# Cached rope keys stored transposed on the host and loaded straight into the key table, with a new table of steps

**Profiler page.** How to read it: one execution, slowest core, us unless ns; L and a number is a source line. 1 busy time by engine, 2 the same in 40 slices (tenths; PEclk the granted TensorE clock), 3 DMA queues, 4 the chain that set the end, 5 groups by cost and what they waited for, 6 DMA issues and landing times.

```text
span 1406.6 us, 34911 instructions; the slowest of 8 cores (1395.3 to 1406.6 us)
## 1 busy us (share of the span) xinstructions
PE 1241.1 (88%) x11700; PEld 962.5 (68%) x11700; DVE 643.6 (46%) x1302; ACT 852.8 (61%) x1830; POOL 238.9 (17%) x251
## 2 busy tenths in 40 slices
PE   3477776774889999999999999999999999999977
PEld 1356563653677877787777877777877777777656
DVE  3245556533545556457445544446334334361222
ACT  3177775461636556668686768686766767656522
POOL 3112110221003203201220122001310221003103
PEclk9999997997989999999999999999999999999999
DMA  7958889989666575554553644244535543258895
GB/s 207 165 97 148 111 123 153 193 194 148 136 177 196 187 225 160 161 173 159 162 160 115 197 140 153 82 151 142 174 108 165 161 136 113 82 174 275 204 284 188
DMA packets 100090, 227.79 MB, mean 162 GB/s; under 512 B 40656, under 2 KB 47440, under 8 KB 99920
## 3 DMA queue, kind: packets, MB, share of 16 engines
q1 hardware_dynamic: 75056, 203.36, 48.8%
q0 software_dynamic: 24864, 22.20, 13.3%
HBM read 235.99 MB, written 28.52 MB: 188 GB/s over the span
## 4 chain that ended last, share of the span: by engine, by line
PE 73%; DMA 13%; DVE 4%; ACT 4%; issue 4%; SPq 1%; POOL 0%; DVEq 0%; ACTq 0%; POOLq 0%
PE bank L812 16%; PE bank L793 14%; DMA wr<-wff_bf 8%; PE bank L713 8%; PE bank L696 7%; PE bank L697 7%; PE bankM L533 3%; PE bankM L546 2%; DMA stg_in<-w_in 2%; PE bankM L617 2%; PE bankM L619 2%; DMA krc<-ckr 2%; DMA x<-xp_all 1%; PE bankM L514 1%; PE bank L743 1%
## 5 line engine op out<-in xcount | busy, mean ns | idle before, releaser
L1048 ACT ACTIVATE PT<-bank 128x512 bf16<-128x512 f32 x576 | 335.8, 595 | 116.7 <-PE bank L697 76.8
L812 PE MATMUL bank<-wr,hid 128*128 128x256 bf16 x2072 | 259.9, 278 | 32.6 <-DMA wr<-wff_bf 31.4
L793 PE MATMUL bank<-xn2T,wr 128*128 128x256 bf16 x2048 | 248.3, 275 | 17.2 <-DMA wr<-wff_bf 14.7
L1562 POOL TENSOR_TENSOR hid<-rl 128x512 bf16<-128x512 f32 (+1 forms) x144 | 154.6, 1076 | 593.7 <-ACT rl L1087 523.6
L713 PEld LDWEIGHTS bank<-V,PT 128*128 128x128 bf16 x2176 | 167.0, 98 | 119.6 <-issue 2.6
L812 PEld LDWEIGHTS bank<-wr,hid 128*128 128x128 bf16 x2072 | 200.2, 100 | 62.5 <-issue 34.9
L793 PEld LDWEIGHTS bank<-xn2T,wr 128*128 128x128 bf16 x2048 | 196.7, 99 | 45.3 <-issue 20.5
L713 PE MATMUL bank<-V,PT 128*128 128x129 bf16 x2176 | 210.6, 220 | 0.8 <-ACT PT L1048 0.8
L696 PE MATMUL bank<-qlatT,KT 128*128 128x512 bf16 x544 | 207.0, 380 | 0.7 <-ACT PT L1048 0.5
L697 PE MATMUL bank<-qrT,krT 128*128 128x512 bf16 x544 | 206.9, 380 | 0.0
L1087 ACT ACTIVATE rl<-bank 128x512 f32<-128x512 f32 x128 | 76.5, 598 | 115.7 <-PE bank L793 114.5
(11 more groups left out here) (190 smaller groups left out, 1802.7 us busy)
## 6 DMA issues: line engine op xcount, KB each, us to landing
wr<-wff_bf SPq DMA_DIRECT2D x259, 512.0 KB, 4.4
x_in<-xp_all SPq DMA_DIRECT2D x33, 512.0 KB, 6.0
wff_bf<-w_ffn POOLq DMA_DIRECT2D x16, 1024.0 KB, 16.1
wt<-wff_bf SPq DMA_DIRECT2D x29, 512.0 KB, 9.3
x<-xp_all SPq DMA_DIRECT2D x16, 512.0 KB, 5.9
y_own<-ff_sb SPq DMA_DIRECT2D x16, 512.0 KB, 4.1
stg_in<-w_in SPq DMA_DIRECT2D x8, 720.0 KB, 5.7
V<-cckv POOLq DMA_DIRECT2D x16, 256.0 KB, 6.2
```

What stands on the lines that cost most here:

```text
L793: ins = pe.matmul(out[:, f2 * n:(f2 + 1) * n], w[:, ch, f2 * 128:(f2 + 1) * 128], t.xn2T[:, ch, 0:n], start=ch == 0, stop=ch == 7)
L812: ins = pe.matmul(out[:, tt * 256:(tt + 1) * 256], t.hid[:, fc, tt * 128:(tt + 1) * 128], w[:, fc % 8, :], start=fc == 0 and tt == 0, stop ...
L1048: act.activation(t.PT[u % 3][:, 0:n], src, AF.Exp, scale=ATTN_SCALE).then_inc(s["s_P"], 1)
L1562: pool.tensor_tensor(t.hid[:, 2 * i:2 * i + 2, 0:n], r, r, ALU.mult).then_inc(s["s_hid"], 1)
```

**Timings so far.**

| | us |
|---|---|
| median of 3 runs | 1407.79 (1404.03 to 1475.75) |
| the profiled execution's own time | 1408.17 |
| its span on the slowest core | 1406.6 |
| spans of the 8 cores | 1395.3 to 1406.6 |
| TensorE (PE) busy | 1241.1 (88%) |
| ScalarE (ACT) busy | 852.8 (61%) |
| VectorE (DVE) busy | 643.6 (46%) |
| GpSimd (POOL) busy | 238.9 (17%) |

**Computes.**

```python
def mla_attend(q_lat, q_rope, ckv, krope, mask):
    s = (jnp.einsum('bqhr,bkr->bhqk', q_lat, ckv).astype(jnp.float32)
         + jnp.einsum('bqhe,bke->bhqk', q_rope, krope).astype(jnp.float32)) * ATTN_SCALE
    ...
    p = jax.nn.softmax(s, axis=-1).astype(ckv.dtype)
    return jnp.einsum('bhqk,bkr->bqhr', p, ckv)

# sample streams, with ckv_past (PAST_LEN, 128) and krope_past (PAST_LEN, 32)
ckv_all = jnp.concatenate([ckv_past, ckv_new], axis=1)
krope_all = jnp.concatenate([krope_past, krope_new], axis=1)
o_lat = mla_attend(q_lat, q_rope, ckv_all, krope_all, None)

# then, for all streams
x = x + rms_norm(mix, g_post_mix)
hid = jax.nn.relu(jnp.einsum('btd,df->btf', rms_norm(x, g_pre_mlp), w_up))
ff = jnp.einsum('btf,fd->btd', jnp.square(hid), w_down)
```

**Modification.** The host lays out each quarter of the cached rope keys as 32 rows of 1024 (block-major, then the key within the block). GpSimd's queue loads them with conversion straight into krT, at the place of the quarter in the ring of three that V uses. The rope transposes, their copies, the buffer krc, their use of a score bank and two semaphores are gone; the score step takes krT at the ring of three and waits for the load itself. The sample queries' rope part gets a buffer of its own, since it had lain where the ring now reaches. The table of steps is another one.

```diff
     elif _t == "k":
         SUSE["k", _g, _i] = len(SFREE)
         SFREE.append(("s_ktc", 4 * _g + _i + 1))
-        SFREE.append(("s_krtc", 4 * _g + _i + 1))
...
 PLAN = (
-    "aaaaaaaaaaaaaaaaaaaaafaafffffffafbfafffabbbabbabfacffffbffafaafcfbfbaf",
-    "ffccfaffffaabaaabfbcbaffafafbfcaabaababaafaffbffbbfffbfafbbxfbf",
+    "aaaaaaaaaaaaaaaaaaaaafaaffafaafffffffafbfbabbbabcbcbfafffaffffffabbaafcf",
+    "afffbcabcfffffbafffbaafafcaabbaaaababfaaccfffabffffbfbfbafbbaf",
...
-    t.ckr = din("ckr", [4, SEQ, 32])
+    t.ckr = din("ckr", [4, 4, 32, 1024])
-    t.qrT_s = t.krT[:, 1024:2048].rearrange("p (h t) -> p h t", h=8)
+    t.qrT_s = sb("qrT_s", [128, 8, 128], BF16)
-    t.krc = nc.alloc_sbuf_tensor_at("krc", [128, 3, 8, 32], BF16, offset=s1 - 1536)
@@ TensorE, step k
-            _, sk = score_bank(use + 1)
-            pe.wait_ge(s[f"d_kc{n % 3}"], 16 * (n // 3 + 1))
-            for j in range(8):
-                ins = pe.transpose(sk[0:32, j * 128:(j + 1) * 128], t.krc[:, n % 3, j, :], t.ident_bf[:])
-            ins.then_inc(s["s_krtr"], 1)
@@ TensorE, step u
                 pe.wait_ge(s["s_ktc"], 4 * st + i // 4 + 1)
-                pe.wait_ge(s["s_krtc"], 4 * st + i // 4 + 1)
+                n = 4 * st + i // 4
+                pe.wait_ge(s[f"d_kc{n % 3}"], 16 * (n // 3 + 1))
...
+                kr = sample_blocks(st, i, quarter_place)[e] * 128
                 pe.matmul(sc[:, e * 256:(e + 1) * 256], t.KT[:, ks], t.qlatT_s[:, :, toks], start=True, stop=False)
-                ins = pe.matmul(sc[:, e * 256:(e + 1) * 256], t.krT[:, ks], t.qrT_s[:, :, toks], start=False, stop=True)
+                ins = pe.matmul(sc[:, e * 256:(e + 1) * 256], t.krT[:, kr:kr + 128], t.qrT_s[:, :, toks], start=False, stop=True)
@@ ScalarE
-        if tok == "k":
-            n = 4 * st + i
-            act.wait_ge(s["s_krtr"], n + 1)
-            use = SUSE["k", st, i] + 1
-            k0 = 128 * score_place(n)
-            act.copy(t.krT[0:32, k0:k0 + 1024], bank_bf[S0 + use % 2][0:32, :]).then_inc(s["s_krtc"], 1)
@@ GpSimd
+        pool.wait_ge(s["s_memset"], 1)
         cache_load(0)
+        rope_load(0)
         cache_load(1)
+        rope_load(1)
         cache_load(2)
+        rope_load(2)
...
-        pool.dma_start(out=t.krc[:, n % 3, :, :], in_=t.ckr[st].rearrange("(q p b) r -> q p b r", q=4, p=128)[i]).then_inc(s[f"d_kc{n % 3}"], 16)
+    def rope_load(n):
+        k0 = 128 * quarter_place(n)
+        pool.dma_start(out=t.krT[0:32, k0:k0 + 1024], in_=t.ckr[n // 4, n % 4]).then_inc(s[f"d_kc{n % 3}"], 16)
...
                 cache_load(n + 3)
+                rope_load(n + 3)
@@ host
-            ... ckr=np.ascontiguousarray(cache_krope[ss]),
+            ... ckr=np.ascontiguousarray(cache_krope[ss].reshape(4, 4, 128, 8, 32).transpose(0, 1, 4, 3, 2).reshape(4, 4, 32, 1024)),
```

More of the change, by code:

```diff
@@ L148 @@
-    "mmfwwfmwmwmffwmmwmwmffmmmwmfwmwwwmfmwwwbfbwffwffffffwffffbbwffwffwffwbffwffwfbwfbfwffwffbwfbfwffwffbwbffwwfwffwfbwffwbwb"
-    "wffwwbfwwwwffffbffffffbf",
-    "mwmmmmmwmwmwwwwwmwwwwmmmwwwmwmmwmwwwwwwwwwwwwwwwwwwwwwwwwwwwwwwwwwwwwwwwwwwwwwwwwwwwwwww",
+    "aaaaaaaaaaaaaaaaaaaaafaaffafafffffffafbfbabbbabcbcbfafffaffffffabbaafcf",
+    "afffbcabcfffffbafffbaafafcaabbaaaababfaaccfffabffffbfbfbafbbaf",
+    "fffbffffffffbfbfbbaabbaaafaxffafaffffaaffafaf",
+    "bfabaffaabaafabfbaaffxfbbfbbamabfabaafaxbbaabbfaabxaffaffmmffmfbffafffabaaf",
@@ new lines @@
+    "mfxfmfmbmfmbmabfbmmmaxmf",
+    "mmammaamfmmmmamfffmffxmfabbfmxbbaabaxbaambmbmmmbaawaxbbabbafwf",
+    "aawabawamaabxaaawwfmmwabfammbfmmmmxmwwawbbbababxbwbaamffbwmbawmxaaaffafwabaabfbawabmffwmmffaf",
+    "abwbawamawmawbfxfmafmfmwabawwmwmamwwwmwmwwbxbffwbwffbwwbwwbfamaafmfwwbawwbamaawwfmawwabbbbfaawwbwwmmfawwawwfabawafawbbaa"
+    "bwbfbwbf",
+    "fmfwmbbffwmffbwfafmamwfammbbwmfabfwmfafbwmbfaafmabwabaaawmaffaawfaawaawbwmmwwbfafwafmwmwwf",
+    "maambaawwfmmwwwfmfamwwffbwmmaamwfwmffbfwwmbbwfwfwbbfbwbbffwmabwwwbawbfmafwwmwfmmwwwfaawfafaawffaabwaaffbafbf",
@@ new lines @@
+    "awabawmaammmawmffbwmmbamwfmfawfmfbabfwffbwffmwfafwfbbwfbafwamfwffwbbafaawababffwwbaaawbbffaaffwwbwaaffamfwaabawmamf",
+    "mawwbambfwamfwfmmaffwfmmfwffmwmmfwmffbwbffbwwwbbwbffwambfaawmwbbfwawaafmbwawfmbwmmaffwaawffwwwfaafwbfbbaaffaafbwffaff",
+    "ambmffwffbmwffamwfmaafmwmmmfwffmwmffwffmwfafbbawbffwbfbfwfbfawbfambfwfmamfbmaafwafwwfafabbwawabwbaffawwffafwfawwf",
+    "abbwaawbafwmammwmafammfwfmmwfmwfwfbmfwbbwwfbfwfmwffbbwwaawbffmmwafwwffwmbfabafwmmfwwfawfafbwaffawfabfawffaabafbfbwaffbwf"
@@ new lines @@
+    "fbawfaaffafwaff",
+    "mffmwmmffmafbfwamaffmmmffwfmfmwffmwffbbbffwaffbwmffabmbfbwfaafabwffmmfbaaffwafabwfbwffabwffbawfaafbawfwfaaffafbbafwafwaf",
+    "afmwfwbmffmfwmffmwffwffmwafwaffmmmwafbafwmffbwbffwwmwbffbbbwwfmaaafwafmwaffwaffwbafmbmbffwwfbmfbaawfafabawfwfwbwaffwaffw"
+    "ffabaffwffbaff",
+    "affmwffmwffmamffwfabfwffbmfwmffawfafwaffaffaafmmmffwmffbbffwffbwfbffbwfbfmwmfafwmaffawwfbbwwfwawafbfabwawfbfwwaawbffaamf"
+    "fmbmfwwfbaafbabaff",
+    "fmfwmwffbmfmfmfamafwfamfmfmwmwfwffwmamffmwwfmmffmbfbwwffwwbwfbffwabffwbfwfbfwbwbaffaawwwwffaaafafwaffbaffabwffabbffwffaw"
@@ L151 @@
+    "fbaffwfafwffbwffwaaffaf",
+    "afbfwmmfmbfafwffawffmawfmfmfawffbbwbffwffwffbbffbwffmbbffwffwmfbfmwfbbwfwwabffmwwwffafaffaabafaawfwmbfafwffaawffaaffaffa"
+    "wffafafwffbwfbmmmwffaamff",
+    "wfwmmmwfmfwmmmffwmfwwmbmmfmmwmfmfwwwwwmmfwwfwwffwffwffffffffbbfwffwffbwffwfbwffbwffwffbwffbwffwfbfwfbfwffwffwbfbbbwfwwfw"
+    "fwfwbwffwwffffffffbff",
+    "mmmwmmmwwwwwmwwwwwwwmwmwwwwmmmmwmwmmwwwwwwwwwwwwwwwwwwwwwwwwwwwwwwwwwwwwwwwwwwwwwwwwwwwwwwww",
 )
@@ L403 @@
     "s_up", "s_rl", "s_hid", "s_wd", "s_ffcp", "s_ffsq", "s_ffsum", "s_ffstat", "s_yt",
-    "s_ktr", "s_krtr", "s_ktc", "s_krtc",
+    "s_ktr", "s_ktc",
     "own_act", "own_dve",
@@ L1058, in fg_sample @@
     def fg_sample(tok, st, i):
-        if tok == "k":
-            n = 4 * st + i
-            act.wait_ge(s["s_krtr"], n + 1)
-            use = SUSE["k", st, i] + 1
-            k0 = 128 * score_place(n)
-            act.copy(t.krT[0:32, k0:k0 + 1024], bank_bf[S0 + use % 2][0:32, :]).then_inc(s["s_krtc"], 1)
-        elif tok == "u":
+        if tok == "u":
             u = FIRST["s", st] + i
@@ L1082, in ff @@
                 act.wait_ge(s["d_cs"], 16)
-                act.wait_ge(s["s_krtr"], 16)
             act.wait_ge(s["s_up"], 16 * k + i + 1)
@@ L1137, in start @@
         dve.memset(t.qrT[1][:], 0.0)
+        dve.memset(t.qrT_s[:], 0.0)
         dve.memset(t.xl_p[:, :, 0:3], 0.0).then_inc(s["s_memset"], 1)
@@ L1809 @@
             xs_tok=np.ascontiguousarray(x_sample[ss].reshape(128, D)),
-            cckv=np.ascontiguousarray(cache_ckv[ss]), ckr=np.ascontiguousarray(cache_krope[ss]),
+            cckv=np.ascontiguousarray(cache_ckv[ss]), ckr=np.ascontiguousarray(cache_krope[ss].reshape(4, 4, 128, 8, 32).transpose(0, 1, 4, 3, 2).reshape(4, 4, 32, 1024)),
             st_h=np.ascontiguousarray(sth.reshape(4, 4, 128).transpose(2, 1, 0)),
```

**Forecast.** TensorE bounds the kernel after 420 us; the change acts in the sample attention. About 7 us of transposes, 5 of copies and perhaps 2 of load end stage one 12 to 14 us sooner; 1407.8 - 12 = about 1396 us, range 1377 to 1411.

**Outcome.** Change in run time: -1.1%.

The changed kernel takes 1393.78 us (median of 4 runs, 1388.57 to 1574.45), the kernel before 1408.37 us (4 runs). The ratio is 0.9894, with a 95% interval of 0.9849 to 0.9940: about 15 us less. One execution of each kernel was disturbed (1574.45 us of the changed kernel, 1475.75 us of the one before); the ratios leave such executions out, the medians and ranges of a kernel count all of its executions.

A forecast was written before the change was run, and what follows sets the result against it.

The forecast's parts named there:

- the sample attention ends 12 to 14 us sooner: Sample attention, 42 to 190 us: without rope transposes and copies, stage one ends 12 to 14 us sooner.
- 7 us of transposes: Sample attention on TensorE: of about 12 us for sixteen groups of transposes, about 7 us lie on the chain of waits.
- 5 us of copies: Sample attention on ScalarE: of some 16 us for the 16 removed copies, 5 us lie on the chain of waits.
- 2 us of load: First load, 21.32 us on the chain: perhaps 2 us go, since 32 long rows replace 128 shorter ones.
- 12 us net: Whole kernel: 12 us of the gain reach the end, as later TensorE stages have no idle time to spend.
- a part of the gain to become waiting for DMA: 190 to 420 us: the same bytes must still pass, so part of the gain becomes DMA waiting; no size given.
- the 64 us of idle TensorE time: 190 to 420 us: TensorE idles 64 us waiting for converted FFN weights; growth by half would give about 1428 us.
- The new table of steps adding some spread in either direction: Order of steps: the new table adds some spread either way, with no gain counted in the 12 us.
- the change takes nothing from TensorE's time behind 420 us: After 420 us: TensorE is the bound, busy 577.19 of 580 us between 530 and 1110, and the change removes nothing there.

**Why the prediction was right on the time, and where it was wrong.**

The prediction was 1396 us; the kernel takes 1393.78, ratio 0.9894 with an interval of 0.9849 to 0.9940. The main cause of the outcome is in two halves of about equal size. The direct load of the rope keys, which takes 128 TensorE transposes and 16 ScalarE copies out of the sample attention, gives 0.9937 (0.9916 to 0.9958) with the old table: 8.8 us. The new table of steps gives 0.9942 (0.9917 to 0.9966) with the old data path: 8.1 us. The prediction gave all of its 12 us to the first half and none to the second. The one was less than said and the other more, so that the total was met is in good part luck.

- The stage. It said that the sample attention ends 12 to 14 us sooner. With the direct load and the old table the last matmul of the sample scores with krT starts 13.5 us sooner (178.2 us in place of 191.7, medians of 8 cores) and the first FFN matmul 12.1 us sooner (229.6 in place of 241.7). Other kernels with the old transposes and the old beginning of the table show these marks up to 3 us ahead of the kernel before, so it is 9 to 14 us. Right, within that spread.
- The terms of that sum. It counted 7 us of transposes, not the 28 us that 128 times 219 ns would make, because eight take 0.55 to 0.97 us on the chain; 5 us of copies; and 2 us of load. With transposes and copies put back beside the direct load the kernel took 1407.19 us, ratio 1.0005, and the first FFN matmul was at 240.1 us. So the two together are the whole gain, and no run shows the 2 us of load. With the transposes alone put back the kernel took 1400.10 us, ratio 0.9955, with that mark at 237.3 us. By the mark the transposes are 7.7 us and the copies 2.8; by the ratios the copies are 7 us and the transposes 2.5. How the sum splits stays open. The page "TensorE: Matmul & The Clock Gate" of the Trainium skill, section "Step-by-step: what each phase is for", says that the drain of one matmul overlaps the fill of the next, so a stream costs less each than one alone; this trace agrees, with 219 ns for one and 0.55 us for eight.
- What reaches the end. It said 12 us net. The direct load with the old table gave 8.8 us, with an interval of 6 to 12: the term was put too high, though barely. It expected a part of the gain to become waiting for DMA, and that is not shown: on core 4 TensorE waits 33.6 us for FFN weights between 190 and 425 us with the direct load and 38.2 us before (medians of 8 cores 28.5 and 30.9). It also read the 64 us of idle TensorE time between 190 and 420 us as waiting for converted weights; 38 us of them are.
- The table. "The new table of steps adding some spread in either direction" is the step that failed: it put the table's gain at nothing, and it is 8.1 us. With the old table up to the first FFN step and the new one behind it, the old data path took 1380.31 us, ratio 0.9817: the new order from the first FFN step on is worth some 25 us by itself. Core 4's DMA engines were 0.99 and 0.96 busy between 290 and 360 us in place of 0.85, and TensorE did 19 us more work between 330 and 400 us. With the new table first and the old one behind it the kernel took 1410.05 us, ratio 1.0035: ahead of the first FFN step the new order loses, and the first FFN matmul comes 15 us later. In front of the new order that costs more, 0.9942 in place of 0.9817, or 17 us. So the table as shipped gives away two thirds of what its later part wins.
- How the later part wins stays open. Two guesses on the weight conversions fell. Sending the last one out some 45 us earlier took a load of weights of 16.5 us out of the end of the chain and gave 1.0039; TensorE had stood still for only 6.9 us meanwhile. Sending it 30 us later in the changed kernel did not cost anything (0.9868). Moving seven conversions ahead in the old table gave 0.9991, but only five of them went out earlier, by 7 to 9 us, and the last one still went out at 366 us where the hybrid of old and new table has it at 324. What is left is the order of the other steps, which decides whether TensorE has work in hand while weights are on their way, alone or with the times of the conversions; neither was run alone. The same page of the Trainium skill, section "Step-by-step: what each phase is for", says that matmuls stay in program order; the traces fit it, in that TensorE stands at an FFN matmul for up to 18.4 us on core 4 with matmuls of the input projection behind it, which then run without a wait.
- Where the gain had to show. The prediction's claim that the change takes nothing from TensorE's time behind 420 us held for the data path: from the first to the last store of the output y the kernels with the old order between the FFN steps need 978 to 981 us. Those with the new order need 975 to 979, so the table wins a few us there too.

**What to carry to other kernels.**

Where each engine follows one fixed order, a change of the order is a change of its own: run it apart from the data path, both ways, before either gets the credit. A DMA piece of the chain is not idle time: read on the engine itself how long it stood still (6.9 of 16.5 us here) before a load is given a price. And compare a mark of one execution only where it moves by more than it does between kernels that are the same up to it (4 us here). Cut a schedule in two at a mark that all kernels share and cross the halves; here that showed a better kernel than either (0.9817 of the time of the kernel before, beside 0.9894 for the change as it stands).

**What the runs showed of the hardware.**

- Loading 64 KB as 32 rows of 1024 elements or as 128 rows of 256 makes no difference that these runs show: with transposes and copies put back the ratio is 1.0005. From issue to landing it took 5.3 us (that kernel) to 7.2 us (direct load, old table) in the one shape and 6.0 us in the other, medians of core 4.
- A load takes longer while DMAs of another engine are under way. GpSimd issues four conversions at 194.62 us in the kernel before and at 185.06 us in the kernel after; SyncE's load of 512 KB of x behind them holds the chain of core 4 for 19.17 us and for 25.39 us. In the kernel before such a load lands in 5.9 us (median). The page "DMA: Bandwidth & Descriptors" of the Trainium skill, section "Issuing engines are not separate DMA queues", says that they all run on the same 16 DMA engines and interleave; the trace agrees, with a DMA share of 0.93 before and 0.96 after between 190 and 250 us.
- The granted clock of TensorE fell to 0.66 of full speed, a mix of its two levels of 1.2 and 2.4 GHz, in the 30 us in which it had stood idle for 18.4 us, and was 0.89 in the same window with the old table up to the first FFN step and the new one behind it, where TensorE was busy 22.38 us of the 30 and not 11.62. Here the table that kept TensorE fed also kept its clock.
